# The step sizes' eviction, one unit later in VectorE's program

### What does this kernel compute?

```python
proj = x @ w_in                                    # (256, 2048) @ (2048, 10304)
z, xbc, dt = jnp.split(proj, [...], -1)            # dt: 64 columns, one per head
xbc = silu(causal_depthwise_conv(xbc, conv_w, conv_b))
dt = softplus(dt + dt_bias)                        # the step sizes
a = -exp(a_log)
adt = dt * a
a_cs = cumsum(adt)                                 # over the 256 tokens
decay = exp(segsum(adt))                           # used by every group of heads
```

### What does the change do?

In VectorE's `dt_task`, a `yield` is put ahead of the first wait. The eviction of dt (three operations) then stands behind the subtractions of unit 10's place and behind that step's part of the convolution. The three later stages of the task on VectorE, each behind a number of yields, stand one unit later too. The tasks of the other engines keep their places.

```diff
             b = ("dt", 0)
             xb, ab, sp, ad, cs = (YT[0:64, i, :] for i in (0, 1, 2, 3, 1))
             dtv, nea = SZ[0:64, 0, :], SZ[0:64, 1, 0:1]
+            yield
             e.wait_ge(*done(b))
             e.wait_ge(*on("vc"))
             e.tensor_scalar(xb, g_of(b)[64:128, 0:T], vc("dtb")[64:128], None, ALU.add).then_inc(
```

### Where does the old version spend its time?

One profiled execution on the slowest core, in us unless ns is written; L12 is line 12 of the kernel. 1 busy time (PEld: TensorE's weight loads), 2 busy tenths in 40 slices (PEclk: granted clock), 3 DMA queues, 4 the chain that ended last, 5 costly groups with the idle time before them and its releaser, 6 DMA issues.

```text
span 2421.9 us, 45332 instructions
## 1 busy us (share of the span) xinstructions
PE 2410.3 (100%) x19568; PEld 2333.9 (96%) x19568; DVE 1571.3 (65%) x2105; ACT 1242.8 (51%) x1427; POOL 89.6 (4%) x68
## 2 busy tenths in 40 slices
PE   9999999999999999999999999999999999999998
PEld 9999999999999999999988899999999999999998
DVE  6778888865577766665575556656655555555556
ACT  5446665654364565554464445445444445455463
POOL 0001000100031000000000000000000000000002
PEclk9999999999999999999999999999999999999999
DMA  7666666657755655547757666666655576655645
GB/s 249 198 194 186 207 189 187 184 185 247 233 165 165 192 166 149 161 151 242 223 192 240 196 197 195 193 185 196 183 190 188 189 237 206 183 172 175 190 158 183
DMA packets 262969, 467.37 MB, mean 193 GB/s; under 512 B 16433, under 2 KB 66161, under 8 KB 260849
## 3 DMA queue, kind: packets, MB, share of 16 engines
q1 hardware_dynamic: 262624, 464.21, 62.2%
q10 hardware_dynamic: 144, 0.26, 0.0%
HBM read 451.64 MB, written 4.26 MB: 188 GB/s over the span
## 4 chain that ended last, share of the span: by engine, by line
PE 97%; DVE 1%; DMA 1%; ACT 1%; issue 0%; ACTq 0%
PE G L676 91%; PE M L676 5%; PE M L689 1%; DMA RAW<-in_ssd_w_in 1%; DVE W L1521 0%; DVE BT L1550 0%; DVE W2m L1521 0%; DVE W0m L1521 0%; DVE E L1606 0%; ACT W0m L1088 0%; DVE E L1647 0%; DVE SZ L1677 0%; DVE E L1608 0%; DVE BT L1543 0%; DVE W L1512 0%
## 5 line engine op out<-in xcount | busy, mean ns | idle before, releaser
L676 PE MATMUL G<-AA,W 128*128 128x256 f32 x7892 | 935.5, 277 | 2.7 <-DVE W L1521 1.6
L676 PEld LDWEIGHTS G<-AA,W 128*128 128x128 f32 x7892 | 913.1, 188 | 8.2 <-issue 3.8
L1521 DVE TENSOR_TENSOR W<-RAW,W 128x1024 fp32r<-128x1024 f32 (+1 forms) x443 | 553.0, 1250 | 359.1 <-ACT W L1088 358.0
L1088 ACT CAST W<-RAW 128x1024 fp32r<-128x1024 f32 (+1 forms) x443 | 461.4, 1047 | 453.1 <-PE G L676 438.8
L676 PE MATMUL G<-AA,WY 128*128 128x256 f32 x2508 | 304.2, 277 | 0.0
L676 PEld LDWEIGHTS G<-AA,WY 128*128 128x128 f32 x2508 | 293.0, 188 | 1.7 <-issue 1.4
L1521 DVE TENSOR_TENSOR WY<-RAW,WY 128x1024 fp32r<-128x1024 f32 (+1 forms) x112 | 140.9, 1260 | 72.9 <-ACT WY L1088 72.8
L676 PE MATMUL G<-W0m,YY 128*128 128x256 f32 x1512 | 183.7, 276 | 0.4 <-DVE W0m L1521 0.2
L676 PE MATMUL G<-W1m,YY 128*128 128x256 f32 x1512 | 182.9, 276 | 0.1
L676 PE MATMUL G<-W,YY 128*128 128x512 f32 x792 | 181.3, 389 | 0.0
L676 PE MATMUL G<-W2m,YY 128*128 128x256 f32 x1488 | 180.4, 276 | 0.0
(11 more groups left out here) (304 smaller groups left out, 2389.8 us busy)
## 6 DMA issues: line engine op xcount, KB each, us to landing
RAW<-in_a_w_in SPq DMA_DIRECT2D x192, 512.0 KB, 4.0
RAW<-in_ssd_w_in SPq DMA_DIRECT2D x160, 512.0 KB, 4.5
RAW<-in_b_w_in SPq DMA_DIRECT2D x128, 512.0 KB, 4.2
RAW<-in_dsa_w_in SPq DMA_DIRECT2D x72, 512.0 KB, 3.7
RAW<-in_ssd_w_out SPq DMA_DIRECT2D x64, 512.0 KB, 4.8
RAW<-in_dsa_w_out SPq DMA_DIRECT2D x64, 512.0 KB, 4.4
RAW<-in_a_w_out SPq DMA_DIRECT2D x64, 512.0 KB, 3.7
RAW<-in_b_w_out SPq DMA_DIRECT2D x32, 512.0 KB, 4.1
```

What stands on the lines that cost most here:

```text
L676: return e.matmul(o, l, r, start=start, stop=stop, skip_group_check=True)
L1088: e.copy(wh[:, 0:n], RAW[:, v % NR, 0:n]).then_inc(*up(cast_done, "cast", v))
L1521: e.tensor_tensor(wl[:, 0:n], RAW[:, v % NR, 0:n], wh[:, 0:n].bitcast(F), ALU.subtract).then_inc(*up(rest_done, "rest", v))
```

### How fast was the old version?

| | |
|---|---|
| time, median of 3 runs | 2423.49 us |
| the profiled execution | 2423.12 us, span 2421.9 us |
| TensorE matmul busy | 2410.3 us (100%) |
| VectorE busy | 1571.3 us (65%) |
| ScalarE busy | 1242.8 us (51%) |
| HBM read | 451.64 MB, 188 GB/s over the span |
| granted TensorE clock, mean | 0.999 of full speed |

### What did the forecast say?

The prediction took TensorE to bound the kernel, idle for only 11.6 us. A new 3.3 us wait less the removed 1.04 us gave about +2.2 us, so 2425.7 us, with a range of 2422.8 to 2427.8 us.

### What happened to the run time?

Run time stayed within half a per cent, up by 0.16%.

The kernel with the change takes 2427.36 us (median of 22 runs, 2426.82 to 2428.91), against 2423.50 us before (22 runs, 2422.88 to 2424.59). The ratio is 1.0016, 95% interval 1.0010 to 1.0022: 3.9 us slower, a small loss that is clear of the noise and lies within 0.2%. The profiled execution's span is 2425.7 us, 3.8 us longer than before.

A forecast was written before the change was run, and what follows sets the result against it.

The forecast's parts named there:

- The wait taken away: TensorE before unit 12: the moved eviction lets its subtraction end in time, removing the 1.04 us idle.
- The eviction's new end and ScalarE: Eviction ends about 45.3 instead of 40.33; ScalarE's Exp moves from 42.09 to 45.3, unit 17's cast ends about 51.9.
- The new wait: TensorE at the step sizes' transposes: ready at 51.6, waits for the scan until 54.9, 3.3 us.
- The term left out: Lower TensorE clock behind the 3.3 us pause: not in the sum, named only as a way to near 2430 us.
- The sum: Whole kernel: +3.3 us new wait less 1.04 us removed wait, about +2.2 us, giving 2425.7 us.
- nothing behind it gives it back: TensorE after the transposes: hardly a wait left, so the about +2.2 us stays in the total.
- The lower clock: TensorE behind the 3.3 us pause: granted clock falls for a while, ending near 2430 us; slower by over 0.2%, chance 0.06.
- the likeliest case: Whole kernel: time within 0.2% of before, chance 0.91, with 2425.7 us predicted.
- the rival: TensorE's clock lowered behind the 3.3 us pause, near 2430 us; slower by over 0.2%, chance 0.06.

### Why was the prediction right, and which term it left out?

A unit is a block of weights that ScalarE casts, VectorE subtracts and TensorE multiplies with. Between the units the step sizes go from VectorE's eviction through ScalarE's Exp and Ln to VectorE's scan and TensorE's transposes, each at a fixed place in its engine's program.

The measured cause of the 3.9 us: TensorE stands for 3.4 us at the transposes of the step sizes, because the scan that feeds them ends at 55.0 us instead of 49.3, and for 3.2 us behind that pause its clock is at half speed, which costs 1.4 us more; a wait of 1.04 us that went away gives back 1.3 us. With the change and the transposes put two units later, so that nobody waits for the late scan, the kernel took 2422.71 us instead of 2427.36.

- **The wait taken away.** It was said that the moved eviction lets unit 12's subtraction run early and saves TensorE's 1.04 us. That held, and was a little more: 1.33 us between the starts of units on TensorE. In the rows, unit 12's 24 matmuls took 3.02 us behind the wait, where another unit's take 2.88 us; and a wait also takes away the overlap of neighbouring units, which is 0.16 us (two units' matmuls take 5.60 us, and the next unit starts 5.44 us behind their start).
- **The eviction's new end and ScalarE.** It was said that the eviction changes places with three subtractions and a row of the convolution, so that Exp starts at about 45.3, and that ScalarE then has 6.5 us of unbroken work until unit 17's cast ends at 51.9 (the two add to 51.8). Measured: Exp at 45.68 and the cast's end at 52.1. Two runs bear the chain out. With the change and ScalarE's Silu (the next function behind Ln) and its table load moved behind that cast, the wait fell from 3.40 to 1.22 us and the time to 2423.31 us. With the eviction moved but VectorE's later stages put back one unit, so that the scan no longer stands behind unit 17's subtraction, the wait was all but gone and the kernel took 2422.60 us.
- **The new wait.** The scan was put at 54.9 and the wait at 3.3 us; they were 55.03 and 3.40. That it takes both halves of the one `yield` was implied: with the eviction moved alone there is hardly a wait, and with the later stages moved alone the kernel took 2423.65 us, as before.
- **The term left out.** The sum was +3.3 - 1.04, about +2.2 us, 2425.7 us; measured were +3.9 us. The step that failed is that the sum put the clock behind the new wait at nothing: it ended with "nothing behind it gives it back", and nothing gave time back, but the pause cost a second time. The lower clock was named only as the way to a loss of over 0.2%, near 2430 us, and left out of the likeliest case because the clock had stayed at 1.00 across a wait of 1.04 us. A wait of 1 us says little of one three times as long, and the trace of before had a long standstill to look at: its last matmul ends at 2415.0 us, and the granted clock is 0.56 in the stretch from 2418 to 2420 us and 0.50 behind it. The clock did fall, for 3.2 us, and cost 1.43 us rather than the 4 us that the rival was priced at. With matmuls put into the wait the clock stayed at 1.00, the start of the transposes did not change, and the kernel took 2425.81 us, close to the sum as predicted.

So the mechanism of the wait and the direction were right, and the miss of 1.7 us is mostly the one term. That the time still lay in the range, near its upper end, is owed to the 2.1 us that the range had above the sum, and not to the sum. What is left, about 0.2 us, fits the profiled executions: the wait cost 0.17 us more than forecast, the gain was 0.29 us larger, and the start was 0.32 us later, which differs between executions anyway. The 1.43 us is read from one execution, of 2426.93 us; the runs reach up to 2428.91 us, and whether the clock cost the slower ones more is not shown.

The Trainium skill, on its page "TensorE: Matmul & The Clock Gate", section "What's actually happening", says that the throttled clock is the default and that activity releases it, with only two levels. This trace agrees on the two levels and on the release: 0.50 behind the pause of 3.4 us, 1.00 again after 3.2 us of matmuls, nothing between the two but the stretches that span a change. That the lower level is the default no run here shows.

### What carries over to other kernels?

One `yield` in an engine's program moves everything behind it in that task, and what counts is not the wait that the moved piece releases but the latest consumer down the line: follow the moved result through each engine's fixed order to the place where the bottleneck engine takes it. Here the eviction's delay of about 5 us was free when the transposes, that place, were moved by two units, and it was also free when VectorE's stage that ends with the scan kept its old place; it cost 3.9 us only where that stage moved along and the transposes did not. And when the sum contains a new pause of the bottleneck engine, look up a pause of that length in the trace before deciding that its clock will hold.

### What did the runs show of the hardware?

The prediction priced a fall of the clock at about 4 us and made it the way to a loss of over 0.2%, with a chance of 0.06; the clock fell, and cost less. A pause of 3.4 us of TensorE was followed by 3.2 us at half clock, 1.43 us in all; pauses of 1.04 us (before the change) and 1.22 us (with the Silu moved) left the clock at 1.00; and 14 matmuls in a pause of the same length, whose result nobody reads, kept it at 1.00 and so took 1.4 us (by the traces) to 1.7 us (by the times, each against the kernel before) off the loss.

An ACT_TABLE_LOAD, which changes the function set on ScalarE, took 1.28 us at each of the two places here. It started 0.02 us behind the instruction ahead of it, and the function that it was for started 0.01 us behind its end. The Trainium skill's page "ScalarE: Activation LUTs", section "What ACT_TABLE_LOAD costs", has about 1283 ns for the load itself, and these rows agree. It adds a drain of about 1380 ns for every switch, which these rows do not show: about 1.3 us is the whole price here.
